# DFT tables over ScalarE's hardware queue, rounded in place, in an eight-core hybrid MLA, S5 and Hyena block

## The diff under test

1. **Loads.** The four tables are loaded by ACT's hardware queue, into plain fp32 views (fw_in, iv_in) of the same bytes in which they are used. fw_hi's is issued in quarter 2 after S of quarter 1 has been read, iv_lo's and fw_lo's in quarter 3 (the second after S of quarter 2), iv_hi's after S of quarter 3.
2. **Rounding.** ACT copies each table onto itself as fp32r (`table`): fw_hi before it stores BT of quarter 3, fw_lo and iv_lo after the signal's high halves, iv_hi after the output of `branch(0, 0)`. PE now waits for these copies.
3. **The signal's high halves** are made by ACT right after `tokens_in(3)`, ahead of the sigmoid and the branch output.
4. **POOL** no longer issues loads. It makes both u_lo between its H walk and the token steps, then walks.

The semaphores of the four first loads of x are renamed and used again; the counts that the tables wait for are 32.

```diff
@@ scalar
+            def table(o, x, name, which):
+                act.wait_ge(ld[which], 32)
+                copy(o[:, :, :, :], x[:, :, :, :]).then_inc(s[name], 1)
...
+                    wait(act, ends["S", 1, 1, 1])
+                    load(fw_in[0][:, :, :, :], a["dft_fw_hi"], "part0")
+                if q == 3:
+                    load(iv_in[1][:, :, :, :], a["dft_iv_lo"], "part3")
+                    wait(act, ends["S", 2, 1, 1])
+                    load(fw_in[1][:, :, :, :], a["dft_fw_lo"], "part1")
                 tokens_in(q - 1)
+                if q == 3:
+                    table(fw_hi, fw_in[0], "fw", "part0")
                 token_weights(q)
+            wait(act, ends["S", 3, 1, 1])
+            load(iv_in[0][:, :, :, :], a["dft_iv_hi"], "part2")
             tokens_in(3)
+            for hf in range(2):
+                copy(u_hi[hf][:, :, :], vtok[:, :, hf * HC:(hf + 1) * HC]).then_inc(s["uh0"], 1)
+            table(fw_lo, fw_in[1], "fw", "part1")
+            table(iv_lo, iv_in[1], "iv", "part3")
             gate_out(1, 0)
             unit_out(("branch", 0), tmp[0][:, :])
...
+            table(iv_hi, iv_in[0], "iv", "part2")
             act.wait_ge(s["psteps"], 1)
@@ gpsimd, own_states
+                for i in range(2):
+                    pool.wait_ge(s["uh0"], i + 1)
+                    low(u_lo[i][:, :, :], vtok[:, :, i * HC:(i + 1) * HC], u_hi[i][:, :, :]).then_inc(s["ul0"], 1)
                 pool.wait_ge(s["bu"], q + 1)
                 for i in range(L):
                     advance(bu[:, i, es, :], bu[:, i - 1, es, :] if i else H[:, es, :], bu[:, i, es, :], 1)
-                    if i == 0:
-                        wait(pool, ends["S", 3, 1, 1])
-                        for o, name in ((fw_hi, "fw_hi"), (fw_lo, "fw_lo")):
-                            pool.dma_start(o[:, :, :, :], a["dft_" + name]).then_inc(ld["fw"], 16)
-                        for o, name in ((iv_hi, "iv_hi"), (iv_lo, "iv_lo")):
-                            pool.dma_start(o[:, :, :, :], a["dft_" + name]).then_inc(ld["iv"], 16)
@@ tensor
-            pe.wait_ge(ld["fw"], 16 * 2)
+            pe.wait_ge(s["fw"], 2)
...
-                        pe.wait_ge(ld["iv"], 16 * 2)
+                        pe.wait_ge(s["iv"], 2)
```

More of the change, by code:

```diff
@@ L300, in build @@
         iv_hi = r("iv_hi", [P, 2, 4, HT], F32R)
+        r = Region(R_U, R_U + 24 * K)
+        fw_in = [r(f"fw_in{i}", [P, 2, 2, T]) for i in range(2)]
+        iv_in = [r("iv_in0", [P, 2, 4, HT]), Region(R_TOP, R_U)("iv_in1", [P, 2, 4, HT])]
         r = Region(R_TOP, R_U)
@@ L355, in build @@
         s_act, s_dve = sem("act_chain"), sem("dve_chain")
-        ld = {n: sem("in_" + n) for n in ("small", "x0", "x1", "x2", "x3", "bias", "hyp", "sel", "uch", "s5", "s5out", "krope", "ukv", "w3_0", "w3_1", "fw", "iv", "own",
+        ld = {n: sem("in_" + n) for n in ("small", "part0", "part1", "part2", "part3", "bias", "hyp", "sel", "uch", "s5", "s5out", "krope", "ukv", "w3_0", "w3_1", "own",
                                           "late", "out")}
@@ L392, in build @@
             "yT", "ygT", "sig", "s5o",
-            "ofh", "ofl",
+            "ofh", "ofl", "fw", "iv",
             "uh0", "ul0",
@@ L1190, in _ @@
             for i in range(KD // 2):
-                act.wait_ge(ld[f"x{i}"], 16)
+                act.wait_ge(ld[f"part{i}"], 16)
                 if i >= 2:
@@ L2236, in _, with low @@
             input_matrices(3, scratch)
+            def low(o, x, hi_):
+                return product(o, x, hi_.bitcast(F32), ALU.subtract)
             def own_states(q):
@@ L2313, in _ @@
             for i in range(KD // 2):
-                sp.dma_start(xc[:, 2 * i:2 * i + 2, :], a["xc"][:, 2 * i:2 * i + 2, :]).then_inc(ld[f"x{i}"], 16)
+                sp.dma_start(xc[:, 2 * i:2 * i + 2, :], a["xc"][:, 2 * i:2 * i + 2, :]).then_inc(ld[f"part{i}"], 16)
             for _, _, kind, c in sorted(order):
```

## What the kernel has to compute

```python
def long_conv(u, h_fwd, h_bwd, bias):
    n = u.shape[1]
    n_fft = 2 * n
    spec_f = jnp.fft.rfft(h_fwd, n=n_fft, axis=0)
    spec_b = jnp.fft.rfft(h_bwd, n=n_fft, axis=0)
    y_f = jnp.fft.irfft(jnp.fft.rfft(u, n=n_fft, axis=1) * spec_f, n=n_fft, axis=1)[:, :n]
    y_b = jnp.fft.irfft(jnp.fft.rfft(u[:, ::-1], n=n_fft, axis=1) * spec_b, n=n_fft, axis=1)[:, :n][:, ::-1]
    return y_f + y_b + u * bias
...
    y = v
    for o, g in enumerate((g1, g2)):
        y = g * long_conv(y, filt[:, o, 0], filt[:, o, 1], bias[o])
```

## Baseline

| | |
|---|---|
| median of 3 runs | 683.51 us (682.18 to 698.68) |
| profiled execution, device time | 685.25 us |
| its span on the slowest core (core 5) | 683.5 us |
| spans of the 8 cores | 667.6 to 683.5 us |
| PE busy | 502.7 us, 74% of the span |
| DVE, ACT, POOL busy | 334.6, 181.3, 174.3 us |
| bytes moved | 114.17 MB, mean 167 GB/s |
| the four tables, POOL's software queue | 4.19 MB |

### Profiler output for the unedited kernel

How to read it: one execution, slowest core, us unless ns; L and a number is a source line. 1 busy time by engine, 2 the same in 40 slices (tenths; PEclk the granted TensorE clock), 3 DMA queues, 4 the chain that set the end, 5 groups by cost and what they waited for, 6 DMA issues and landing times.

```text
span 683.5 us, 7877 instructions; the slowest of 8 cores (667.6 to 683.5 us)
## 1 busy us (share of the span) xinstructions
PE 502.7 (74%) x2737; PEld 327.1 (48%) x2737; DVE 334.6 (49%) x631; ACT 181.3 (27%) x272; POOL 174.3 (26%) x248
## 2 busy tenths in 40 slices
PE   1754997879987568878501969877769868769985
PEld 1613876666664225656101536647568555223331
DVE  1689800744372535298892014387685866120011
ACT  3345223231352623465300011123131121110010
POOL 0029860000003840477238001132130402000000
PEclk9976999768899959999955985899969969868988
DMA  8997168103712200411890492434011699999990
GB/s 247 343 328 250 51 91 113 32 6 70 253 31 87 99 12 0 139 30 35 257 359 15 119 369 83 184 120 189 7 56 62 221 356 304 335 339 336 338 394 21
DMA packets 39299, 114.17 MB, mean 167 GB/s; under 512 B 2329, under 2 KB 13209, under 8 KB 35676
## 3 DMA queue, kind: packets, MB, share of 16 engines
q1 hardware_dynamic: 35168, 102.64, 45.4%
q10 hardware_dynamic: 3516, 6.83, 4.7%
q0 software_dynamic: 576, 4.19, 1.8%
HBM read 111.83 MB, written 0.26 MB: 164 GB/s over the span
## 4 chain that ended last, share of the span: by engine, by line
PE 46%; DVE 19%; DMA 11%; issue 10%; ACT 5%; POOL 2%; POOLq 2%; SPq 2%; ACTq 1%; DVEq 1%
PE PS L566 15%; PE PS L559 5%; DVE tmp L1583 5%; PE PS L560 5%; PE PS L561 5%; DMA first_plain<-in_ada_w 5%; DMA fw_lo<-in_dft_fw_lo 2%; DVE tw L1583 2%; DMA uch<-us 2%; DMA plain<-in_ada_w 2%; PE PS L702 2%; PE PS L980 1%; DVE sd L1583 1%; PE PS L786 1%; SPq L2334 1%
## 5 line engine op out<-in xcount | busy, mean ns | idle before, releaser
L2148 POOL TENSOR_TENSOR y_lo<-tw,y_hi 128x1024 fp32r<-128x1024 f32 x8 | 19.0, 2372 | 118.8 <-ACT y_hi L1173 118.8
L559 PE MATMUL PS<-u_hi,fw_hi 128*128 128x256 f32 x64 | 20.7, 323 | 38.4 <-issue 38.4
L566 PE MATMUL PS<-late_plain,mT 128*64 128x512 f32 (+1 forms) x184 | 41.9, 618 | 1.7 <-ACTq L1532 1.7
L559 PE MATMUL PS<-h_hi,whi 128*128 128x512 f32 x80 | 34.4, 431 | 6.6 <-DVE wlo L1586 6.6
L1586 DVE TENSOR_TENSOR wlo<-raw,whi 128x1024 fp32r<-128x1024 f32 (+1 forms) x14 | 18.3, 1308 | 36.6 <-ACT whi L1166 35.8
L559 PEld LDWEIGHTS PS<-u_hi,fw_hi 128*128 128x128 f32 x64 | 13.9, 218 | 41.9 <-issue 41.9
L566 PE MATMUL PS<-plain,silx 128*64 128x512 f32 x128 | 31.1, 637 | 3.9 <-DMA plain<-in_ada_w 3.9
L560 PE MATMUL PS<-h_lo,whi 128*128 128x512 f32 x80 | 33.2, 415 | 0.0
L561 PE MATMUL PS<-h_hi,wlo 128*128 128x512 f32 x80 | 32.9, 411 | 0.0
L2219 POOL MEMSET cbd<- 128x2048 f32 x1 | 1.8, 1804 | 117.1 <-DVEq L1599 117.1
L2148 POOL TENSOR_TENSOR y_lo<-tmp,y_hi 128x512 fp32r<-128x512 f32 x16 | 20.5, 1278 | 41.0 <-ACT y_hi L1173 41.0
(11 more groups left out here) (437 smaller groups left out, 1312.6 us busy)
## 6 DMA issues: line engine op xcount, KB each, us to landing
plain<-in_ada_w SPq DMA_DIRECT2D x21, 1024.0 KB, 12.2
plain<-in_w_in SPq DMA_DIRECT2D x15, 1024.0 KB, 13.3
late_plain<-in_ffn_w_gu SPq DMA_DIRECT2D x13, 1024.0 KB, 16.8
raw<-in_w_in SPq DMA_DIRECT2D x12, 512.0 KB, 5.0
late_plain<-in_ffn_w_down SPq DMA_DIRECT2D x6, 1024.0 KB, 20.2
plain<-in_ffn_w_down SPq DMA_DIRECT2D x5, 1024.0 KB, 21.6
late_plain<-in_ffn_w_gu SPq DMA_DIRECT2D x6, 768.0 KB, 16.7
plain<-in_window SPq DMA_DIRECT2D x4, 1024.0 KB, 9.3
```

The lines of the kernel that those rows point to most:

```text
L559: pe.matmul(o, w[0], x[0], start=first, stop=False)
L566: ins = pe.matmul(PS[half(hf), 512 * b:512 * b + n], x, w[hf], start=first, stop=last)
L2148: return pool.tensor_tensor(o, x, y, op)
```

## Measured

The edit saved 4.3% of the run time.

| | before | after |
|---|---|---|
| median, first comparison | 684.26 us | 655.57 us, ratio 0.9574 [0.9552, 0.9595] |
| second comparison | 686.19 us | 653.84 us, ratio 0.9540 [0.9487, 0.9594] |
| third comparison, on another chip than the second | 689.02 us | 653.58 us, ratio 0.9495 [0.9460, 0.9531] |
| profiled execution, device time | 685.25 us | 653.76 us |
| its span, slowest core | 683.5 us (core 5) | 651.9 us (core 3) |

The kernel became 4.3 to 5.1% faster. Forecast were 649 us and a gain of 34.8; measured were gains of 28.7, 32.4 and 35.4 (differences of the medians). In some executions of these kernels the cores of one die run at a lower clock and the time is some per cent longer; the ratios leave them out, the medians and the ranges of single runs do not.

The account below looks back on a forecast made before the run. Phase 3 was taken as bound by POOL's queue: landing, walk, low half in turn. Y moves from 401.7 to 366.9, 34.8 us, with all behind it: 683.5 - 34.8 = 648.7, forecast 649 us, range 644 to 659.

Parts of the forecast that it names:

- POOL's stop of 23.8 us: Phase 3, after POOL's first token step: its drain waits for its own four loads; moving them removes the gap.
- B: Rival: tables land late, ACT stands 4 + 8 us, PE free at 352 at the latest; gain 24, 659 us; chance 0.09.
- D: Rival: ACT's drains wait for its loads as POOL's did, at three places; slower, 714 us; chance 0.03.
- C: Rival: POOL stops anyway, held off by DVE's walk until 362.2; gain 21, 662 us; chance 0.03.
- A: Rival: DVE's and POOL's walks hinder each other more, full blocking and eight slow steps; gain 31.6, 652 us; chance 0.09.
- E: Rival: a later stage gives back 10 to 30 of the 34.8 us; around 670 us; chance 0.04.
- The pattern is unchanged: Ada on PE: load waits from the last three ada_w chunks stay as before, so first matmul to Y remains 19.7 us.
- behind Y everything hangs on events of the chain: After Y: window, glu and FFN chunks are issued as slots come free, so the span moves with Y, 34.8 us.
- The prediction's own last sign of being wrong: After Y: a shift of phase 4 smaller than that of Y would show the forecast wrong.

Follow-up runs that it names:

- c2: The changed kernel with one 256 KB load issued by POOL behind its first token step; the load landed 7.5 us after issue, Y did not move; no median given.
- c1: The changed kernel itself run again, beside variants on the same chip; 653.8 us, ratio 0.954 to the kernel before.
- d3: The changed kernel itself run once more, beside two other variants on the same chip; 653.6 us, ratio 0.950 to the kernel before.
- e2: The kernel before with only the new order (u_hi early on ACT, both u_lo ahead of POOL's token steps), loads still on POOL; 666.2 us, ratio 0.973.
- c4: The changed kernel with u_lo[1] behind POOL's token steps and ACT's sigmoid ahead of iv_lo's copy; 652.9 us, ratio 0.952 to the kernel before.
- e6: The changed kernel with only u_lo[0] ahead of POOL's token steps, u_lo[1] behind them; 654.1 us, ratio 0.955 to the kernel before.
- c3: The changed kernel with u_lo[1] behind POOL's token steps, timed again beside the changed kernel; 655.7 us, ratio 0.956 to the kernel before.
- d1: The changed kernel with each of ACT's four table copies made twice; profiled execution 662.2 us, four runs 659.8 to 684.1, too wide for a ratio.

## Afterwards

### Why the prediction was right, point by point

Core 3 of after reached the chunks of quarter 3 2.5 us earlier than core 5 of before (314.27 against 316.80), long before the edits matter, so its times stand below with 2.5 added.

| step | predicted | measured (+2.5) |
|---|---|---|
| POOL's stop of 23.8 us goes; it waited for its own loads | yes | yes, and shown by c2 |
| ACT is not stopped by its loads | 0 | 0 |
| a table copy on ACT | 2.2 us | 1.91 |
| u_lo[0] ready | 330.9 | 330.2 |
| the branch product begins | 336.2 | 334.6 |
| the branch product | 3.65 us | 5.50 |
| PE begins the spectra | 339.9 | 340.1 |
| the spectra | 5.8 us | 6.6 |
| from the first ada matmul to ada's end | 19.7 us | 21.0 |
| ada ends | 365.4 | 367.7 |
| POOL's walk ends | 357.1 | 353.8 |
| DVE's token steps begin | 346.1 | 349.3 |
| DVE's walk ends, last ahead of Y | 366.8 | 368.7 |
| Y | 366.9 | 368.8 |
| behind Y, against before | 0 | +3.8 (slowest cores), +4.5 (mean); +0.9 and +1.6 (means of c1, d3) |

**The mechanism** held: the new wait chain is branch, spectra, ada, with DVE's walk as the last (by 1.0 us on core 3, 2.0 in the mean; its sequencer releases Y on all eight cores). Rivals B and D did not happen (no copy waited for a load, no drain of ACT for a landing), C is refuted by e2 and c2, and A's mechanism was there in part. Of E, a later stage that gives time back, there are 1 to 5 us of the 10 to 30.

**The sizes that missed.** Of the sum's terms DVE's walk was mis-sized, in two errors of opposite sign. Each u_lo cost DVE about 2.1 us (2.42 - 0.36, 2.58 - 0.43), 4.2 together, where 4.0 was taken. But I priced POOL's token steps beside DVE's token steps only, not beside its H walk. That took from 331.38 to 346.78, 15.4 us, where it took 12.0 before (330.05 to 342.07). In turn POOL's steps took 2.6 us in the mean ((351.25 - 330.41) / 8) and not 2.94, so POOL was done 3.3 us early and most of DVE's token steps ran free. The net is 1.9 us.

**The start of the spectra was hit by luck.** ACT was 1.6 us earlier with the sigmoid than forecast, in part because a table copy took 1.91 us and not 2.2, and the branch product took 1.85 us longer. The prediction took its 3.65 us over "as before", from a row at clock 1.00, and PE had now waited 3.1 us ahead of it and got 0.51. In c1 the four cores that waited 3.3 us took 5.0 to 5.2 for the branch and the four that waited 2.0 took 3.65; in c4, though, four cores took 5.35 after a wait of 2.0, so what brings the clock down there stays open. Y doesn't show this miss, as it waits for DVE.

The spectra and ada cost 2.1 us more on PE than forecast. The granted clock of core 3 was 0.81 from 335 to 366. The row of ada:

```profile
344.00:366.00 22.00, 17.65 (x66) 4.94 (x65) 20.93 (x52) 0.00 (x0) 6.21 (x12) 0.81 0.92 280
```

I had taken the fastest matmuls of the spectra before, 0.12 us apart, where here they are 0.13 apart (337.54 to 343.93 for 48). In e6, c1 and c3, at clock 1.00, the spectra took 5.9 us, as forecast. ada was forecast at core 5's 19.7, but in the mean of the cores it took 17.6 us before and 20.2 after (clock 0.93 and 0.80, load waits 2.2 and 2.3) and 21.2 in c1, where the clock was 0.95 and PE waited 5.6 us for ada_w. "The pattern is unchanged" holds for the profiled cores and not for the mean.

```profile
340.00:346.00 6.00, 6.00 (x45) 6.00 (x46) 5.48 (x26) 2.52 (x2) 4.87 (x13) 0.81 1.00 318
340.00:346.00 6.00, 6.00 (x33) 2.45 (x33) 5.48 (x24) 0.00 (x0) 4.86 (x13) 1.00 1.00 297
```

**The step that failed** is "behind Y everything hangs on events of the chain ... so they move with it", by which the span goes down by what Y does. The prediction's own last sign of being wrong came true: the shift of what follows was smaller than that of Y. Y of the two slowest cores moved by 35.4 us, of which 2.5 were the luck of an earlier start, the spans by 31.6. For the mean of the cores, Y moved by 32.6 and in the repeats by 31.6 and 31.0, because I had worked from core 5, whose Y at 401.7 was 5.4 us later than the cores' mean. Behind Y the slowest core of after took 3.8 us more than that of before at nearly the same clock (0.83 both), so for these two the clock does not explain it and the cause is open. In the repeats the slowest core is one that takes long behind Y (286.8 in c1, 286.0 in d3, against means of 282.3 and 283.0), where before it was one with a late Y, as Y lay 16 us apart on the cores then and lies 4 apart now. The mean span of the cores fell by 28.1, 30.7 and 29.5 us (after, c1, d3). The three comparisons give 28.7, 32.4 and 35.4, around 32; the forecast of 34.8 is at their upper end. What remains open is why the gain of the same pair of kernels differs by 7 us between the three comparisons. The medians of before vary more between them (684.3 to 689.0) than those of after (653.6 to 655.6).

### What to carry to other kernels

A gap that the chain calls "issue" may be an engine draining: compare its end with the landings of the loads which that engine issued itself. Loads issued by POOL in the middle of its arithmetic cost here their whole landing at the next drain (7.0 us for 256 KB, 20 to 26 us for 4 MB); the same loads on ACT's hardware queue cost 0.35 to 0.6 us of issue each. And work a forecast out on the mean core too, with the clock of busy stretches: the profiled core is the unlucky one, and part of its lateness goes without the change.

### What the runs showed of the hardware

The granted clock differs by pairs of cores. Behind Y in c1, cores 0 and 1 had 0.87 and 0.88, cores 2 and 3 both 0.81; in c3 cores 0 to 3 had 0.82, 0.82, 0.82, 0.81 and cores 4 to 7 0.87 or 0.88; in c4 the pairs had 0.85 and 0.85, 0.82 and 0.81, 0.81 and 0.81, 0.87 and 0.87; in d1 cores 4 and 5 had 0.78 each beside 0.85 or more on all others. Such a pair took 3 to 7 us longer behind Y than the cores at 0.85 or more of its run. It held the slowest core in c1, c3 and c4, but not in d1, where core 1 had 0.88 and started Y 6 us after core 4.

A two-input DVE instruction beside a long POOL instruction is not slowed in proportion: 192 and 2 x 96 columns took 2.42 and 2.58 us, as long as POOL's 2.52 and 2.45 next to them.
